# Second layer's front: keys' norms and compression between slabs of the query projection

## What was changed

Norm gains of the keys' and the queries' input move from the activation into the rows of the weights: POOL multiplies each of a slab's 8 row blocks by its gain before it splits the slab, and one set of activation tiles serves both projections. Both projections go in slabs of 256 columns over all 8 feature tiles. The compression's turning, its hidden layer, the keys' norms and their turning stand between these slabs. A head is no longer copied twice side by side before it is turned; the turning is done by two products with the identity, one into each half of the bank. The queries' norm is done for 8 heads at a time, the first half before the last slab, with the factor 0.125 taken into the root. The barriers inside the front are gone. In the later layer's sliding-window attention the keys are turned in the same way. The diff, cut to its core:

```diff
+            for k in range(kt if gain else 0):
+                w = raw[:, nw * k:nw * k + nw]
+                g.ts(w, w, gain(k), MUL).then_inc(*G.up())
+            if gain:
+                g.wait_ge(*G.now())
             g.ts(hi[:, 0:m], raw[:, 0:m], 1.0, MUL, 0.0, ADD).then_inc(*G.up())
...
-        self.after_mlp0 = Next("nkv", p("kv_norm_g"), "mlp0", False)
+        self.after_mlp0 = Next("nkv", lambda k: 1.0, "mlp0", False)
...
+    def key_heads(self, t):
+
+        return self.kvt[:, t, 256:768].rearrange("p (a n) -> p a n", a=2)[:, :, 0:128]
+
+    def halves_pe(self, e, bank, o, src):
+
+        for u in range(2):
+            t = e.mm(bank[64 * u:64 * u + 64, o:o + 128], src, self.ident, True, True)
+        return t
+
+    def blocks_in_pe(self, e, name, c0):
         for g in range(2):
             bank, free = self.ps.take(name, "turned", g)
             e.wait_ge(*free)
             for t in range(4):
+                e.wait_ge(*self.C.at("kv0", t))
+                i = self.halves_pe(e, bank, 128 * t, self.kvt[:, t, c0 + 64 * g:c0 + 64 * g + 64])
+            i.then_inc(*self.P.up(name, "turned", g))
+
...
+    def keys_pe(self, e):
...
+        for a in range(2):
             for g in range(2):
+                bank, free = self.ps.take("kk", "turned", a, g)
+                e.wait_ge(*free)
+                for t in range(4):
+                    e.wait_ge(*D.at("kk", "normed", t))
+                    c0 = 256 + 256 * a + 64 * g
+                    i = self.halves_pe(e, bank, 128 * t, self.kvt[:, t, c0:c0 + 64])
+                i.then_inc(*P.up("kk", "turned", a, g))
...
     def nsa_pe(self, e):
         P, C, D, A = self.P, self.C, self.D, self.A
-        for c0, n in ((0, 512), (512, 256)):
-            self.lin_tok(e, f"kv{c0}", A["w_kv"], 0, 8, c0, n, self.xact_t, 4, lambda k: D.at("nkv", k),
-                         None if c0 else self.roots_once(e, "nkv", "mlp0", True))
-        P.mark("used", "kv")
-        self.barrier(e, P, "kv")
-        self.keys_pe(e, "ks", self.keys_t[0])
-        self.keys_pe(e, "kw", self.keys_t[1])
-        self.compress_pe(e, "cmpk", self.cmp_t[0], A["cmp_w1_k"], True)
-        self.compress_pe(e, "cmpv", self.cmp_t[1], A["cmp_w1_v"], False)
         W = A["b_w_in"][0]
-        for c0 in (0, 512):
-            self.lin_tok(e, f"bq{c0}", W, 0, 8, c0, 512, self.xact_t, 4, lambda k: D.at("nq", k))
-        self.lin(e, "bgate", W, 0, 8, [1060 - 128], self.xact)
-        P.mark("used", "bq")
+        normed = lambda k: D.at("nkv", k)
+
+        def kv(c0):
+            self.lin_tok(e, f"kv{c0}", A["w_kv"], 0, 8, c0, 256, self.xact_t, 4, normed,
+                         None if c0 else self.roots_once(e, "nkv", "mlp0", True),
+                         gain=lambda k: self.p("kv_norm_g", k))
+
+        def queries(c0):
+            self.lin_tok(e, f"bq{c0}", W, 0, 8, c0, 256, self.xact_t, 4, gain=lambda k: self.p("norm_mix_g1", k))
+        kv(0)
+        kv(256)
+        self.blocks_in_pe(e, "cmpk", 0)
+        kv(512)
+        self.blocks_in_pe(e, "cmpv", 128)
+        queries(0)
+        self.hidden_pe(e, "cmpk", 0, A["cmp_w1_k"])
+        queries(256)
+        self.compressed_pe(e, "cmpk", 0)
+        self.hidden_pe(e, "cmpv", 1, A["cmp_w1_v"])
+        queries(512)
+        self.keys_pe(e)
+        queries(768)
+        self.compressed_pe(e, "cmpv", 1)
+        self.lin(e, "bgate", W, 0, 8, [1060 - 128], self.xact, gain=lambda k: self.p("norm_mix_g1", k))
+        self.headnorm_pe(e, "q0", self.query_half(0)[1], 4, 8)
         bank, free = self.ps.take("bgate", "turned")
         e.wait_ge(*free)
         e.wait_ge(*C.at("bgate", "sigmoid"))
         for t in range(4):
             i = e.tr(bank[:, 128 * t:128 * t + 128], self.gf[:, 128 * t:128 * t + 128], self.ident)
         i.then_inc(*P.up("bgate", "turned"))
-        self.headnorm_pe(e, "bqn", lambda t: self.bq[:, t, 0:768], 4, 12)
-        self.barrier(e, P, "bqn")
-        self.headnorm_pe(e, "bqm", lambda t: self.bq[:, t, 768:1024], 4, 4)
+        self.headnorm_pe(e, "q1", self.query_half(1)[1], 4, 8)
         self.barrier(e, P, "bq")
-        self.attention_pe(e, "nsa", self.nsa_units(), self.nsa_at, [D.at("end", "bq"), C.at("end", "bq")])
+        self.attention_pe(e, "nsa", self.nsa_units(), self.nsa_at, [C.at("q1", "turned", 3)])
         self.lin(e, "out1", A["w_out"][1], 0, 8, [128 * n for n in range(8)], self.xact,
                  lambda k: D.at("nsa", "o", k))
         P.mark("used", "out1")
         self.barrier(e, P, "nsa")
 
...
+        kv(0)
+        kv(256)
+        self.blocks_in_act(a, "cmpk")
+        kv(512)
+        for t in range(4):
+            a.wait_ge(*C.at("kv512", t))
+            if t > 1:
+                a.wait_ge(*D.at("kk", "ss", t - 2))
+            a.f(self.sq.tiles[t % 2][:, 0:256].rearrange("p (a n) -> p a n", a=2), self.key_heads(t),
+                ACT.Square).then_inc(*C.up("kk", "sq", t))
+        a.wait_ge(*D.at("cmpk", "blocks"))
+        self.blocks_in_act(a, "cmpv")
+        a.wait_ge(*D.at("kk", "ss", 3))
+        a.f(self.kss[:, :], self.kss[:, :], ACT.Sqrt, scale=1.0 / 64, bias=self.c("eps6")).then_inc(*C.up("kk", "root"))
+        queries(0)
+        self.hidden_act(a, "cmpk", 0)
+        queries(256)
+        self.compressed_key_act(a)
+        self.hidden_act(a, "cmpv", 1)
+        queries(512)
+        roots(0)
+        self.keys_act(a)
+        queries(768)
+        roots(1)
+        a.wait_ge(*P.at("cmpv", "cmp"))
+        a.f(self.vcm[0:31, :], self.ps.of("cmpv", "cmp")[0:31, 0:128], ACT.Copy).then_inc(
+            *self.ps.give(C, "cmpv", "cmp"))
         a.wait_ge(*D.at("bgate", "rooted"))
         a.f(self.gf[:, :], self.gf[:, :], ACT.Sigmoid, bias=self.p("b_gate_b")).then_inc(*C.up("bgate", "sigmoid"))
+        self.headnorm_turned_act(a, "q0", 4, 8, lambda pr: self.p("b_q_norm_g"), lambda pr: self.bqT[:, pr, :])
         a.wait_ge(*P.at("bgate", "turned"))
...
+        d.set(self.sm[:, 60:61], 64e-6).then_inc(*D.up("eps of queries"))
         self.roots_dve(d, "nkv", True)
-        self.barrier(d, D, "kv")
-        self.keys_dve(d, "ks", self.keys_t[0], self.kvt, 256, (None, 0))
-        self.keys_dve(d, "kw", self.keys_t[1], self.kvt, 512, (None, 0))
-        self.compress_dve(d, "cmpk", self.cmp_t[0], 0, "pe_k", True)
-        self.compress_dve(d, "cmpv", self.cmp_t[1], 128, "pe_v", False)
-        for k in range(8):
-            self.part_dve(d, "nq", k, lambda k: self.p("norm_mix_g1", k))
+        self.blocks_dve(d, "cmpk", 0, "pe_k")
+        for t in range(4):
+            d.wait_ge(*C.at("kk", "sq", t))
+            d.red(self.kss[:, 4 * t:4 * t + 4], self.sq.tiles[t % 2][:, 0:256].rearrange("p (h d) -> p h d", d=64),
+                  ADD).then_inc(*D.up("kk", "ss", t))
+        self.blocks_dve(d, "cmpv", 1, "pe_v")
+        d.wait_ge(*C.at("kk", "root"))
+        d.recip(self.kss[:, :], self.kss[:, :]).then_inc(*D.up())
+        d.wait_ge(*D.now())
+        for t in range(4):
+            v = self.key_heads(t).rearrange("p a (g d) -> p a g d", g=2)
+            r = self.kss[:, 4 * t:4 * t + 4].rearrange("p (a g) -> p a g", a=2).unsqueeze(3).to_broadcast([128, 2, 2, 64])
+            d.tt(v, v, r, MUL).then_inc(*D.up("kk", "normed", t))
+        self.compressed_key_dve(d)
+        for i in range(2):
+            T, src = self.query_half(i)
+            self.headnorm_dve(d, f"q{i}", src, T["nt"], 8, T["ss"], T["sq"])
         d.wait_ge(*P.at("bgate", 0))
         d.tt(self.gf[:, :], self.ps.of("bgate", 0)[:, :], self.rb[:, :], MUL).then_inc(
             *self.ps.give(D, "bgate", 0))
         D.mark("bgate", "rooted")
-        self.headnorm_dve(d, "bqn", lambda t: self.bq[:, t, 0:768], 4, 12, *self.bq_hn)
-        self.barrier(d, D, "bqn")
-        self.headnorm_dve(d, "bqm", lambda t: self.bq[:, t, 768:1024], 4, 4, *self.bqm_hn)
-        d.wait_ge(*C.at("bqm", "turned", 1))
-        d.ts(self.bqT[:, :, :], self.bqT[:, :, :], 0.125, MUL).then_inc(*D.up())
-        d.ts(self.bqm[:, :, :], self.bqm[:, :, :], 0.125, MUL).then_inc(*D.up())
+        d.wait_ge(*C.at("bgate", "turned"))
         d.ts(self.gv[:, :], self.gts[:, 0, :], self.c("rowok"), MUL).then_inc(*D.up())
         self.barrier(d, D, "bq")
...
-        self.keys_pe(e, "swk", self.swk_t)
-        self.attention_pe(e, "swa", self.swa_units(), self.swa_at, [D.at("swq", "scaled"), D.at("swq", "sinks")])
+        for g in range(2):
+            bank, free = self.ps.take("swk", "turned", g)
+            e.wait_ge(*free)
+            for t in range(4):
+                e.wait_ge(*D.at("swk", "normed", t))
+                i = self.halves_pe(e, bank, 128 * t, m["at"][:, t, 512 + 64 * g:576 + 64 * g])
+            i.then_inc(*P.up("swk", "turned", g))
+        self.barrier(e, P, "swk")
+        self.attention_pe(e, "swa", self.swa_units(), self.swa_at,
+                          [C.at("swk", "turned", 1), D.at("swq", "scaled"), D.at("swq", "sinks")])
```

(139 more changed lines are left out.)

52 lines of the change are left out of this document (23 added, 29 removed).

## The program it belongs to

```python
kv = (rms_norm(h, kv_norm_g) @ w_kv).reshape(B, S, 6, G, HD)          # 768 columns, G = 2, HD = 64
k_c, v_c, k_s, v_s, k_w, v_w = (kv[:, :, i] for i in range(6))
idx = np.arange(n_cmp)[:, None] * CMP_STRIDE + np.arange(CMP_L)[None, :]   # 31 blocks of 32 tokens

def compress(t, pe, w1, w2):
    blk = t[:, idx] + pe[:, None, :]
    blk = blk.transpose(0, 1, 3, 2, 4).reshape(B, n_cmp, G, CMP_L * HD)
    return jax.nn.gelu(blk @ w1) @ w2                                 # w1: 2048 x 256

k_cmp = rms_norm(compress(k_c, pe_k, w1_k, w2_k), k_norm_g[0])
v_cmp = compress(v_c, pe_v, w1_v, w2_v)
k_blk = rms_norm(k_s, k_norm_g[1])
k_win = rms_norm(k_w, k_norm_g[2])
...
u = rms_norm(x, norm_mix_g[l]) @ b_w_in[i]                            # 1060 columns
q = rms_norm(u[..., :NSA_W].reshape(B, S, NSA_HEADS, HEAD_DIM), b_q_norm_g[i])
qm = rms_norm(u[..., NSA_W:NSA_W + MEM_W].reshape(B, S, MEM_HEADS, HEAD_DIM), mem_q_norm_g[l])
gates = jax.nn.sigmoid(u[..., NSA_W + MEM_W:] + b_gate_b[i]).reshape(B, S, NSA_HEADS, 3)
nsa_out = nsa_attention(q, gates, *shared)
```

## Where the time went without the edit

| | before |
|---|---|
| median of 3 runs | 3851.34 us (3849.34 to 3855.65) |
| the profiled execution | 3848.68 us |
| its span | 3846.9 us |
| PE busy | 3495.2 us (91%) |
| DVE / ACT / POOL busy | 1898.0 / 751.9 / 1620.0 us |
| mean granted clock of PE | 0.942 |

### Profiler output for the unedited kernel

One profiled execution on the slowest core, in us unless ns is written; L12 is line 12 of the kernel. 1 busy time (PEld: TensorE's weight loads), 2 busy tenths in 40 slices (PEclk: granted clock), 3 DMA queues, 4 the chain that ended last, 5 costly groups with the idle time before them and its releaser, 6 DMA issues.

```text
span 3846.9 us, 44799 instructions
## 1 busy us (share of the span) xinstructions
PE 3495.2 (91%) x18996; PEld 2710.7 (70%) x18996; DVE 1898.0 (49%) x2919; ACT 751.9 (20%) x1638; POOL 1620.0 (42%) x486
## 2 busy tenths in 40 slices
PE   7989999777989999999998786999997997889998
PEld 5757888665668887888786476778875774648885
DVE  2245445426855446544406556464447737544334
ACT  2241111224531111000110432010012124120001
POOL 4414656150024655666553000655652411425552
PEclk9999999877999999999999688999998998989999
DMA  4102433230013333242341000423233524313220
GB/s 139 67 23 67 141 121 132 70 101 12 1 34 102 129 120 123 96 132 88 98 131 55 10 2 9 136 94 98 88 99 138 183 97 139 111 37 99 90 97 33
DMA packets 250679, 340.45 MB, mean 89 GB/s; under 512 B 9808, under 2 KB 180048, under 8 KB 247920
## 3 DMA queue, kind: packets, MB, share of 16 engines
q1 hardware_dynamic: 227600, 300.43, 23.8%
q10 hardware_dynamic: 22880, 37.16, 2.8%
HBM read 307.95 MB, written 25.43 MB: 87 GB/s over the span
## 4 chain that ended last, share of the span: by engine, by line
PE 84%; DVE 10%; ACT 3%; issue 1%; DMA 1%; POOL 1%; ACTq 0%; DVEq 0%; SPq 0%; POOLq 0%
PE bank L113 81%; PE bank L116 3%; DVE scr L136 1%; DVE al L146 1%; DVE rb L136 1%; DVE rb L158 1%; DVE x L146 1%; DVE st L151 0%; ACT ah L131 0%; ACT L131 0%; DMA raw<-in_ffn_w_gate 0%; POOL wlo L136 0%; ACTq L106 0%; ACT p L131 0%; DMA macc<-in_masks 0%
## 5 line engine op out<-in xcount | busy, mean ns | idle before, releaser
L143 POOL TENSOR_SCALAR whi<-raw 128x2048 fp32r<-128x2048 f32 x241 | 485.2, 2013 | 2146.5 <-PE bank L113 1382.8
L136 POOL TENSOR_TENSOR wlo<-raw,whi 128x2048 fp32r<-128x2048 f32 x241 | 1136.2, 4714 | 20.1
L113 PE MATMUL bank<-ah,whi 128*128 128x512 f32 x2408 | 964.6, 401 | 64.8 <-DVE al L146 40.6
L113 PE MATMUL bank<-al,whi 128*128 128x512 f32 x2408 | 958.1, 398 | 0.0
L113 PE MATMUL bank<-ah,wlo 128*128 128x512 f32 x2408 | 957.2, 397 | 0.0
L113 PEld LDWEIGHTS bank<-ah,whi 128*128 128x128 f32 x2408 | 455.9, 189 | 188.9 <-issue 38.2
L113 PEld LDWEIGHTS bank<-ah,wlo 128*128 128x128 f32 x2408 | 455.8, 189 | 112.0
L113 PEld LDWEIGHTS bank<-al,whi 128*128 128x128 f32 x2408 | 456.2, 189 | 110.9 <-issue 1.2
L113 PE MATMUL bank<-hh,whi 128*128 128x512 f32 x1040 | 411.4, 396 | 0.0
L113 PE MATMUL bank<-hl,whi 128*128 128x512 f32 x1040 | 410.8, 395 | 0.0
L113 PE MATMUL bank<-hh,wlo 128*128 128x512 f32 x1040 | 410.8, 395 | 0.0
(11 more groups left out here) (398 smaller groups left out, 4196.7 us busy)
## 6 DMA issues: line engine op xcount, KB each, us to landing
raw<-in_w_in SPq DMA_DIRECT2D x34, 1024.0 KB, 5.4
raw<-in_w_mlp_in SPq DMA_DIRECT2D x32, 1024.0 KB, 5.5
raw<-in_w_mlp_out SPq DMA_DIRECT2D x32, 1024.0 KB, 7.0
raw<-in_w_ada SPq DMA_DIRECT2D x24, 1024.0 KB, 5.3
raw<-in_ffn_w_gate SPq DMA_DIRECT2D x22, 1024.0 KB, 5.3
raw<-in_ffn_w_up SPq DMA_DIRECT2D x22, 1024.0 KB, 5.3
raw<-in_ffn_w_down SPq DMA_DIRECT2D x22, 1024.0 KB, 5.0
raw<-in_w_ffn_in SPq DMA_DIRECT2D x22, 1024.0 KB, 5.0
```

The lines of the kernel that those rows point to most:

```text
L113: return self.eng.matmul(out, lhsT, rhs, start=start, stop=stop, skip_group_check=True)
L136: return IDLE if self.eng is None else self.eng.tensor_tensor(out, a, b, op)
L143: return self.eng.tensor_scalar(out, a, s1, s2, op0, op1)
```

## Measured

Change in run time: -1.3%.

The changed kernel took 3801.32 us (median of 4 runs, 3798.1 to 3802.56) beside 3850.34 us for the kernel before (4 runs, 3848.4 to 3855.65): ratio 0.9869, 95% interval 0.9852 to 0.9886, so 49 us or 1.3% faster. The profiled execution took 3802.56 us.

A forecast was written before the change was run, and what follows sets the result against it. The front was taken as bound by waits between engines, not any one engine's work. Terms -45 - 12 + 4 - 1 = -54 us, less 1 us or nothing for delays on DVE, gave 3797 us, 3779 to 3816 in 8 of 10 cases.

The forecast's parts named there:

- The change takes that work into the queries' projection: Front, norms and compression ahead of the queries' projection: moved into it, they leave 33 us in place of 78, saving 45.
- POOL's slab still fits under 11.6 us: Both projections: the gains add about 3 us to POOL's 2.0 + 4.6 us a slab, 9.8 us, under PE's 11.6.
- The way that would have ended slower: Both projections: gains cost POOL triple, PE starves 5 us at eight slabs, half clock; 40 + 35 us, near 3870; slower 0.03.
- What POOL's longer work delays on VectorE, 1 us or nothing: VectorE beside POOL: POOL's longer work takes 1 us or nothing off the saving.
- 18 us to be left: Front's end, gates' product to attention: first half's norm runs early, 18 us left of 30.5, saving 12.
- The turning by 64 half-width products: Work staying on PE within the queries' projection: the turning estimated at 9 to 18 us, say 13.
- The hidden layers at full clock: Compression on PE: both hidden layers, 13.9 us each at half clock, take about 14 us together at full clock.
- Waits for slabs whose buffers the compression's weights hold: Queries' projection: PE waits 3 us for slabs because the compression's weights occupy their buffers.
- The first slab's wait for all 8 feature tiles and the delay behind it: Front's start: the first slab needs all 8 tiles while the previous layer still makes the last, costing about 4 us.
- their pace of 11.6 us a slab: Both projections: a slab of 256 columns keeps taking 11.6 us.
- 41 us forecast up to the gates' product: Front before its end: 45 us saved by moving the work, against 4 us lost at the first slab.
- The later layer's keys: Later layer's sliding-window attention: turning its keys the new way saves 1 us at most.

## Review

### Why the prediction was right, and where it was not

Forecast were 3797 us (3779 to 3816) and 53 us off the front, the stretch from the first product of the keys' and values' projection to the first product of attention. Measured were 3801.3 us and 51 us. The total held; the attribution and several terms did not, and their misses cancelled in part, which was luck.

**The main cause.** The front was bound by waits between engines, with PE at half clock, and that is where the time came from: PE's waits in it fell from 61.6 to 21.7 us, and the products of the compression's hidden layers from 27.8 to 14.6 us busy. What removed them is that the pieces (both keys' norms, both compressions) no longer wait for one another and begin beside the keys' last slab. With the work done in one piece ahead of the queries' projection but without barriers the kernel took 3807.4 us; with the pieces again in the order of before, each behind a barrier and each turned only then, 3841.8 us. So 34 to 37 of the 49 us hang on pieces that overlap (7 of them by way of one row of additions that POOL slowed in that run). How much of it is the barriers, the order or the early turning was not separated. The kernel with the barriers is still 8.5 us faster than the one before (ratio 0.9978), with the copies, one of two norms and the scaling anew gone.

**"The change takes that work into the queries' projection"**: this step named the wrong source. Work placed between the queries' slabs made a front of 147.3 us, work done ahead of them 153.8 us, and the kernels' times, 3801.3 and 3807.4 us, are not clear of the noise. Of the 6.5 us, 5.1 lie behind the gates' product, where VectorE's products for both halves of the queries ran beside POOL. Without POOL's multiplications by the gains the two fronts were 137.5 and 135.4 us, so the placing in itself was worth nothing: overlapped with each other and with the last slab of keys, the pieces leave PE only 0.4 us to wait.

**"POOL's slab still fits under 11.6 us"**: it didn't. I scaled the cost of one 128x2048 instruction down to 128x256 and put 3 us a slab (and the sum 2.0 + 4.6 + 3 is 9.6, not the 9.8 us written); eight multiplications took 7.2 us (0.9 us each), so a slab cost 13.7 us. With them left out the kernel took 3792.2 us, 9 us less by the medians. In the front they cost some 7 us: 3.8 us of waits for slabs, 0.9 to 2.0 us each, and 1.5 us of lower clock behind two of them (a slab of 13.1 us in place of 11.6). The way that would have ended slower, PE starving for 5 us at each slab, had the right cause and far too large a size; its 35 us for half clock over 100 us of work also don't follow from the doubling that the prediction used elsewhere.

**"What POOL's longer work delays on VectorE, 1 us or nothing"**: four products of 128x512 took 10.4 us where 2.5 us were measured with POOL held back, 8 us on the path at the front's end. Holding POOL back won nothing in the median (3804.8 us), as POOL then worked beside attention, which took 14 us longer. Three instructions of VectorE at the keys' first slab (they add to the tile macc; 2.3 us together before) were stretched in the same way, to 8.1 us. They read a buffer of weights, and so the third slab of keys was loaded late. The Trainium skill ("GPSIMD Engine Reference", Specifications) says that GpSimd's interface to SBUF is shared with VectorE, with contention for instructions that run in a 2-port mode or have two inputs in SBUF. The trace agrees as far as it goes: the products of two SBUF operands were stretched, while the sums over the last axis just ahead of them, with one operand and POOL at work as well, took their 0.67 us each. Additions of a column to 128x31, with one tensor operand, were stretched too (32 of them 11.9 us in place of 5.0); whether they run in a 2-port mode no trace shows.

**"18 us to be left" at the front's end**: from the gates' product to attention it took 15.5 us of the 30.5 before, and the size was luck. The 18 us held nothing for POOL's 8 us on this path; without them, with POOL held back, the same end took 7.1 us. The early norm of the first half does shorten the end: with it done late the end took 21.1 us. But it made ScalarE late with the keys' copies, so PE waited 3.3 us ahead of the last slab and ran that slab in 13.1 in place of 11.6 us; with the late norm neither was there, and the kernel took 3801.2 us, the same as with the early one.

**The other terms.** The turning by 64 half-width products, put at 13 us, took 7.7 us (2.0, 2.0 and 3.7). The hidden layers at full clock, put at 14 us, took 14.6. Waits for slabs whose buffers the compression's weights hold, put at 3 us, were nothing: all 3.8 us for slabs went with the gains' multiplications. The first slab's wait for all 8 feature tiles and the delay behind it, put at 4 us, was 3.2 us (14.8 us to its end in place of 11.6). The projections did not keep their pace of 11.6 us a slab: three of four slabs of queries took 13.1 us and the second slab of keys 14.1. So 41 us forecast up to the gates' product were 36 measured (167.8 to 131.7 us), and 12 behind it were 15. What stood in the chain of before and is gone is also the second norm behind its barrier and two scalings by 0.125 (1.76 and 0.60 us).

**The later layer's keys**, put at 1 us: no gain is seen. That layer's attention took 45.3 us before, from its first product to the end of its last result, and 51.5 us after, by a longer stay at half clock. In one of the seven traces with the changed form it was 45.3 us as well; what decides it stays open.

### What to carry to other kernels

Where a stage is short pieces handed from engine to engine, first let the pieces overlap one another: drop the barriers, start each piece's first step under the last big product, and look whether PE still waits, before weaving them into the next projection. Work moved to an idle engine is priced by its own small instructions, not by scaling a large one, and against the slab's time on PE. Work taken away from beside one stage of VectorE lands beside the next: measure the whole, not the stage that got shorter.

### What the runs showed of the hardware that was not expected

A short wait of PE can cost more than its length: behind waits of 0.9, 2.0 and 3.3 us (at 761, 783 and 802 us) the clock read 0.75, 0.76 and 0.72 over a 6 us stretch that followed, and the slab took 13.1 in place of 11.6 us, so 1.5 us each, whatever the wait. The length doesn't decide whether it falls: a wait of the same 0.9 us at 741 us left the clock at 1.00, and so did one of 2.3 us before the last slab of queries in the kernel with the barriers (a slab of 11.6 us).

A multiplication on POOL of 128x256 by a column of factors took 0.90 us and one of 128x128 0.58 us (4.66 us for 8), while 128x2048 by a constant took 1.9 us and 128x1024 1.04 us: per element the first form is nearly four times as dear. Part of that is a fixed share: from the smaller to the larger shape the first form grows by 2.5 ns a column and the second by 0.84.

The two engines' stretching isn't one-sided: POOL's eight multiplications took 11.3 us beside VectorE's work at 689 us, and 7.2 us alone. And small instructions meet it too. With POOL held back, two of VectorE's instructions on 128x2 elements, 0.16 us elsewhere, took 3.9 and 3.8 us; they ended at 834.99 and 841.44 us, and the subtractions that POOL ran beside them at 834.96 and 841.42. A sum over the last axis at 836.97 us, beside the second subtraction, took its usual 0.5 us for two.
